# Two directions of a recurrence run on from tile to tile, the backward one two turns later

## The diff under test

The six weaves become one. The preparations of rounds 1 to 5 are one line, and each direction's rounds are one line. A preparation waits, turn by turn, until both directions have ended the round two before its own, and it issues the loading of its inverses itself, once both have used the inverses before them. A direction starts a round when the inverses of that round have been issued. The backward direction begins two turns later than the forward one.

```diff
+def later(turns, line):
+
+    for _ in range(turns):
+        yield True
+    yield from line
...
+TURNS_LATER = 2
...
             load_inverses(ahead, 0, sides, scratch, signals, side_q)
-            for rnd in range(len(ROUNDS[0])):
-                weave(*([prepared(rnd + 1)] if rnd + 1 < len(ROUNDS[0]) else []),
-                      *(rwkv_round(line, side, rnd, C, vnat, consts_, Ys[side.d])
-                        for side, line in zip(sides, (core, beside))))
-                if rnd + 1 < len(ROUNDS[0]):
-                    load_inverses(ahead, rnd + 1, sides, scratch, signals, side_q)
-                if rnd + 2 == len(ROUNDS[0]):
-                    last_round(sides)
+            last, inverses_on_the_way = len(ROUNDS[0]) - 1, [0]
+
+            def preparations():
+                for rnd in range(1, last + 1):
+                    while any(len(side.ended) < rnd - 1 for side in sides):
+                        yield True
+                    yield from prepared(rnd)
+                    while any(len(side.inverse_used) < rnd for side in sides):
+                        yield True
+                    load_inverses(ahead, rnd, sides, scratch, signals, side_q)
+                    inverses_on_the_way.append(rnd)
+                while any(len(side.ended) < last for side in sides):
+                    yield True
+                last_round(sides)
+
+            def rounds(line, side):
+                for rnd in range(last + 1):
+                    while len(inverses_on_the_way) <= rnd:
+                        yield True
+                    yield from rwkv_round(line, side, rnd, C, vnat, consts_, Ys[side.d])
+
+            weave(preparations(), *(later(TURNS_LATER * side.d, rounds(line, side))
+                                    for side, line in zip(sides, (core, beside))))
```

## What the kernel has to compute

```python
def wkv7_step(S, inp):
    r, w, k, v, a, b = inp
    sa = jnp.einsum('bhvk,bhk->bhv', S, a)
    S = S * w[:, :, None, :] + sa[..., None] * b[:, :, None, :] + v[..., None] * k[:, :, None, :]
    return S, jnp.einsum('bhvk,bhk->bhv', S, r)
...
    for d in range(2):
        S0 = jnp.zeros((B, RW_HEADS, RW_N, RW_N), jnp.float32)
        S_c, yc_d = direction(cx, d, S0)
        _, yl_d = direction(lat, d, S_c)
        y_lat.append(yl_d)
```

## Baseline

| | us |
|---|---|
| median of 3 executions | 3936.83 (3936.17 to 3943.21) |
| profiled execution, its time | 3933.36 |
| profiled execution, span | 3931.6 |
| TensorE busy in the span | 3396.2 (86%) |
| VectorE busy | 1158.0 (29%) |
| ScalarE busy | 677.9 (17%) |
| GpSimd busy | 333.5 (8%) |

### Profiler output for the unedited kernel

The page is one execution under the profiler, slowest core; times in us unless marked ns, Lnnn a source line. Parts: engine busy times, 40 slices in busy tenths (PEclk is TensorE's granted clock), DMA queues, the critical chain, the costliest instruction groups (busy, mean ns, idle before and its releaser), DMA issues. The chain is left out here.

```text
span 3931.6 us, 50852 instructions
## 1 busy us (share of the span) xinstructions
PE 3396.2 (86%) x21532; PEld 1979.3 (50%) x21532; DVE 1158.0 (29%) x2238; ACT 677.9 (17%) x1295; POOL 333.5 (8%) x463
## 2 busy tenths in 40 slices
PE   8999998999969899897799997897777999587777
PEld 4767476575524555676333332556676546332222
DVE  2214212323322176654200000244544335300000
ACT  1105012102110134421100000223121022100000
POOL 0000000000000000000111111125733000000000
PEclk9999999999989999997899999897677999699999
DMA  4110222533471200104899997411002110699999
GB/s 139 65 64 28 86 76 96 165 110 130 156 247 43 90 7 1 33 12 161 291 395 395 396 395 266 141 38 20 18 16 87 70 56 18 257 357 401 403 403 362
DMA packets 276790, 637.93 MB, mean 162 GB/s; under 512 B 65348, under 2 KB 128148, under 8 KB 269270
## 3 DMA queue, kind: packets, MB, share of 16 engines
q1 hardware_dynamic: 266518, 611.61, 41.9%
q0 software_dynamic: 10048, 23.07, 2.5%
HBM read 593.59 MB, written 41.05 MB: 161 GB/s over the span
## 5 line engine op out<-in xcount | busy, mean ns | idle before, releaser
L391 PE MATMUL bank<-weights_l,hT_l 128*128 128x256 f32 (+3 forms) x1552 | 477.3, 475 | 11.5 <-ACT values_l L321 4.4
L391 PEld LDWEIGHTS bank<-weights_l,hT_l 128*128 128x128 f32 (+1 forms) x1552 | 334.2, 221 | 151.9 <-issue 76.4
L1894 PE MATMUL bank<-expert_weights_l,expert_tokensT_l 128*32 128x512 f32 x3072 | 337.9, 596 | 12.7 <-DMA expert_weights_l<-in_moe_w 11.2
L386 PE MATMUL bank<-hT_l,weights_l 128*128 128x512 f32 (+1 forms) x832 | 288.0, 509 | 0.8 <-DVE padded_l L2963 0.8
L2107 PE MATMUL bank<-expert_weights_l,expert_tokensT_l 128*64 128x512 f32 x912 | 216.0, 621 | 69.8 <-DMA expert_weights_l<-in_moe_w 68.8
L386 PEld LDWEIGHTS bank<-hT_l,weights_l 128*128 128x128 f32 x832 | 161.4, 195 | 125.7 <-issue 114.8
L1894 PEld LDWEIGHTS bank<-expert_weights_l,expert_tokensT_l 128*32 128x32 f32 x3072 | 108.3, 110 | 228.4 <-issue 227.4
L1317 PE MATMUL bank<-hT_l,gate_weights_r 128*128 128x512 f32 x384 | 201.1, 651 | 5.2 <-ACT gate_rows_r L1324 4.7
L2107 PEld LDWEIGHTS bank<-expert_weights_l,expert_tokensT_l 128*64 128x64 f32 x912 | 71.9, 141 | 203.2 <-issue 163.3
L1768 POOL DMA_INDIRECT expert_rows_l<-normed_rows,row_numbers_l x12 | 11.5, 957 | 1874.2 <-DMA row_numbers_l<-selected_rows 1870.8
L1929 PE MATMUL bank<-expert_weights_l,rows 128*32 128x512 f32 x1536 | 167.9, 592 | 0.9 <-ACT rows L1969 0.9
(11 more groups left out here) (535 smaller groups left out, 4657.9 us busy)
## 6 DMA issues: line engine op xcount, KB each, us to landing
expert_weights_l<-in_moe_w SPq DMA_DIRECT2D x180, 2048.0 KB, 25.0
ada_weights_r<-in_ada_w SPq DMA_DIRECT2D x48, 1024.0 KB, 5.1
rows<-in_moe_w SPq DMA_DIRECT2D x11, 2048.0 KB, 25.2
weights_l<-in_w_in SPq DMA_DIRECT2D x9, 2048.0 KB, 8.1
weights_l<-in_w_in SPq DMA_DIRECT2D x15, 1024.0 KB, 5.2
gate_weights_r<-in_w_in SPq DMA_DIRECT2D x24, 512.0 KB, 5.8
weights_l<-in_od_w_in SPq DMA_DIRECT2D x7, 1024.0 KB, 5.7
gate<-gate_rows_r SPq DMA_DIRECT2D x24, 256.0 KB, 5.7
```

The costliest lines, as they stand in the source:

```text
L386: ins = pe.matmul(bank[:n, :m], w_sb[:, k, s:s + n], xT[:, k, t:t + m], start=k == 0, stop=k == kt - 1)
L391: ins = pe.matmul(bank[r:r + x.shape[1], :n], x, w_sb[:, k, :n], start=k == 0, stop=k == kt - 1)
L1894: return pe.matmul(bank[q * STRIP:(q + 1) * STRIP, :], xs[:, k, e, g * STRIP:(g + 1) * STRIP], w[:, j, h * HALF:(h + 1) * HALF], start=k = ...
```

## Forecast, written ahead of the run

It took TensorE's woven order, some 76 us a later round, as the limit over the inverses' loop of 72 us. A last use at 3044 against 3037 and 5 us at the end gave +12 us: 3949 us, range 3927 to 3964.

## Timing with the edit

The kernel now needs 0.93% more time.

The changed kernel takes 3975.18 us (3973.37 to 3977.71) against 3939.37 us before (four executions each), a ratio of 1.0093, 95% interval 1.008 to 1.0106: 36 us slower. The profiled execution took 3977.71 us. Of the 44 us between the two profiled executions, 39 lie in the recurrence. The next two fences are the profile's stretches of the recurrence, of the kernel before and of the changed kernel, in microseconds of busy time and instructions by engine, then the mean granted clock of TensorE.

The account below looks back on a forecast made before the run.

Parts of the forecast that it names:

- Direction: slower: Whole kernel: in all +12 us, 3949 us; chance of slower 0.48, within 0.2% 0.25, faster 0.27.
- There is no idle join to remove.: TensorE around the change: it already works through one woven order, so a wait of one line holds all three.
- The preparation comes two turns behind the forward batched products, so the third use of the inverses is 13 us late.: Second round: chunk matrices are made after the wait for the previous inverse, adding 13 us; third use at 2816.
- The way of the inverses over GpSimd then needs 72 us in the later rounds.: Later rounds: 55 us from sending to use, plus 17 us for two 7 us turns with the matrices' products.
- The woven order of a latent round takes some 76 us, as it gives waits back.: TensorE in later rounds: 77 us falls to some 76, as part of 23.6 us of step waits goes.
- The last use near 3044 against 3037: Last use of the inverses: three rounds of some 76 us after 2816 put it near 3044, against 3037 before.
- 5 us lost at the end: End of the recurrence, 38 us behind the last use: loses about 5 us, since two backward turns run alone.

## Review

### Why the prediction was right in direction and wrong in size

- *Direction: slower.* Right: 36 us slower, where 12 us were forecast. The time, 3975 us, lies above the stated range (3927 to 3964 us).
- *"There is no idle join to remove."* Right, and more: with the delay set to zero the new weave is the old program, instruction by instruction. The delay of two turns is the whole change.
- *The preparation comes two turns behind the forward batched products, so the third use of the inverses is 13 us late.* Right in the mechanism and undersized: the distance between the second and the third use grew from 54.3 to 72.5 us, by 18 us, with 13.4 us of waiting for the returned inverses.
- *The way of the inverses over GpSimd then needs 72 us in the later rounds.* Undersized: the two turns were taken at the average turn of 7 us, 17 us with the matrices' products. From the batched products to the sending of the next matrices it took 25.8 and 30.2 us (2822.0 to 2847.8, 2903.1 to 2933.3). With the 52.2 us from sending to use in the third round (2769.8 to 2822.0) I estimate 78 to 82 us for this loop, just short of the 81.1 and 84.7 us after which the inverses were used without a wait.
- *The woven order of a latent round takes some 76 us, as it gives waits back.* This is the step that failed. From the fourth to the fifth use it took 84.7 us without any wait for inverses, against 77.0 us before, and 6.8 of the 7.7 us more are busy time of as many matmuls (1085 and 1086), at a granted clock of 0.68 instead of 0.74. Only the idle time was reckoned, and the matmuls were taken to last as before; over the recurrence they took 17.7 us more. And the waits were not given back: those for the step matrices, behind VectorE, rose from 23.6 to 42.1 us, since both directions now meet a block of the preparation on VectorE. (With zeros for the inverses these waits are 35.7 us, and 21.1 us when that block is shortened too.)
- *The last use near 3044 against 3037, and 5 us lost at the end.* The last use came at 3068.8: 6 us of the miss stand at the third use, 19 us in the three rounds behind it. The last use of before is at 3025.8, since the last round has no preparation to hold it (66.8 us, not 78); the piece behind the last use lasts 50.1 us before and 49.5 us after, so nothing is lost there. For the kernel before, the two slips cancel.

The main cause of the 36 us is that the same matmuls take TensorE longer, because under the new order more of them run at the lower level of its clock. In the kernel with its real inverses this is 17.7 of the 39.3 us by which the recurrence lasts longer; with the two waits that grew made nearly equal in both orders (inverses and VectorE block taken out, as below) it is 26.7 of 33.1 us. With two turns the values products (values by masked grams) are the group that shows it: before, both directions' ran in one go at 1.00 granted clock (2.4 GHz), 22.5 us in all; two turns apart, most stand behind a wait and run at 0.50 (1.2 GHz), 40.9 us in all. The table compares each delayed order with the order of before, in us:

| delay, and what both kernels leave out | time | recurrence | TensorE busy in it | values products |
|---|---|---|---|---|
| one turn, nothing | 3938 to 3938 | 0.0 | +3.3 | 22.5 to 29.2 |
| two turns, nothing | 3939 to 3975 | +39.3 | +17.7 | 22.5 to 40.9 |
| three turns, nothing | 3938 to 3970 | +36.0 | +21.8 | 22.5 to 26.3 |
| two turns; zeros for the inverses | 3913 to 3947 | +34.6 | +23.6 | 23.4 to 40.8 |
| two turns; also six of eight VectorE instructions of a block of the preparation | 3895 to 3932 | +33.1 | +26.7 | 23.3 to 40.2 |
| two turns; also seven eighths of the values products | 3907 to 3903 | -12.0 | -7.0 | 4.9 to 7.5 |

With zeros in place of the inverses the loop over GpSimd holds nothing, and 33 us stay. With the VectorE block shortened too, TensorE's waits for step matrices are 19.9 and 21.1 us, and 37 us stay: neither wait is needed for the loss. With most of the values products left out as well, the difference is gone. This last step proves less than it seems to: without the delay the kernel became 12 us slower, as its other matmuls took 15.8 us more and TensorE's idle time grew by 11.8 us. And the values products are not always the ones that pay: with three turns they are split just the same and take 26.3 us, mostly at 1.00, while other matmuls took longer, above all the products of states and step matrices (32.8 to 41.6 us). So it is not the splitting that makes a product slow, but where it comes to stand.

In the kernel with its real inverses the loss reads, from the profile of the recurrence, as 17.7 us of longer matmuls, 14.4 us more waiting for inverses, 18.5 us more for step matrices, less 11.3 us of other waits. These sums are not causes one by one: taking out the waits for inverses, and then evening out those for step matrices, left the difference as it was. The Trainium skill, "Perfetto Trace Analysis", section "Matmul Optimizations", says that the matmul engine scales power with its use, so that matmuls should run back to back in batches. The trace agrees in part: 16 products behind a wait ran at 0.50, 32 in one go at 1.00, but with three turns 16 alone also ran at 1.00. The Trainium skill's page "TensorE: Matmul & The Clock Gate", section "HAM oscillation — how this bites in real kernels", describes clock loss behind DMA waits; here it stands behind waits of 2.04 us for ScalarE and 5.75 us for VectorE.

Not tried, and so open: to bring only the values products back together in the kernel with its real inverses. How much of the 36 us there would go with a higher clock, and how much with the 21.6 us of added idle time, was not separated.

### What to carry to other kernels

When lines of work are staggered to fill each other's waits, look first at which matmuls come to stand right behind a wait, and at the granted clock in their stretches: a run moved there can take nearly twice as long (16 values products 3.7 us instead of 1.9 to 2.0), and no list of waits shows that. Price a turn by its own rows and not by the round's average, above all when it comes to lie in a loop. If a wait is taken out and the difference stays, compare the busy time of the same instructions before looking for another wait.

### What the runs showed of the hardware

The same wait ahead of a run does not cost the same everywhere. In the kernel before and in the changed one TensorE waits 2.04 us for the same sigmoids of ScalarE, and its granted clock falls to 0.50 behind the wait in both. Before, transposes stood in that stretch and the values products behind it ran at 1.00; in the changed kernel the values products stood in it.

Leaving work out made a kernel slower. Without the delay, with zeros for the inverses and the shortened VectorE block, leaving out seven eighths of the values products (23.3 us down to 4.9 us) raised the time from 3895 to 3907 us. TensorE's busy time fell by only 2.6 us, since the other matmuls took longer at a mean granted clock of 0.70 instead of 0.77, and its idle time grew by 11.8 us, as waits for VectorE showed that the products had covered. With the delay the same cut raised the granted clock from 0.72 to 0.75 and saved 29 us.
